# Six places in a two-block transformer kernel where the order of the helper engines' work is changed

## The edit

Six reorderings; no arithmetic is added or taken away, and no DMA.

1. First attention head: VectorE makes the first low half after `pre(0)` as before, the second only after the probabilities of head 0.
2. End of HGRN2: `gate(8)` moves behind `join` and the last copy of scores; `gate(9)` behind one weight block; the four copies and squares come ahead of `gate(2)` and the silu.
3. Merged quarters: VectorE makes the low part of quarter k-1 first and the weight block's low parts last in each round; ScalarE takes the quarter's high part ahead of the weight block's.
4. Convolution network's last trip: block r+4 is split around `end` of step 9, and the first half of r+5 moves ahead of `early` of step 10, on both engines.
5. Value transposes: groups 8 and 9 take feature half 0 of both token halves and wait for two blocks of v; groups 10 and 11 take feature half 1 and wait for four.
6. Bonus: the product of r, k and r_k comes ahead of `lows("lora2")`; `lows("mem2_v", 0, 1)` ahead of two of the page-wide products.

```diff
@@ TensorE, turn_tokens
-        b, c0 = q % 4 // 2, q % 2 * 4
+        b, c0 = (q % 4 // 2, q % 2 * 4) if q < 8 else (q % 2, q % 4 // 2 * 4)
+        if q in (8, 10):
+            pe.wait_ge(s["u_evac"], SEG["rw_v"] + q - 6)
         if q == 8:
-            pe.wait_ge(s["u_evac"], SEG["rw_v"] + 4)
             pe.wait_ge(s["rw_centre"], 1)
@@ ScalarE, end of HGRN2
-        if i == len(HG_STEPS) - 2:
-            act.wait_ge(s["u_evac"], SEG["w_in"] + 40)
-            gate(8)
...
     join()
     take_scores(17)
+    act.wait_ge(s["u_evac"], SEG["w_in"] + 40)
+    gate(8)
+    highs("na_o", 1, 1)
     gate(9)
-    highs("na_o", 1, 1)
-    gate(2)
-    f(t.page[4], t.page[4], ACT.Silu).then_inc(s["hg_silu"], 1)
     for q in range(4):
...
         f(t.page[6][:, c], t.page[13][:, c], ACT.Square).then_inc(s["hg_sq"], 1)
+    gate(2)
+    f(t.page[4], t.page[4], ACT.Silu).then_inc(s["hg_silu"], 1)
@@ ScalarE, merged quarters
     for q in range(4):
-        highs("hg_o", q, 1)
         if q:
             operand_quarter("merged", t.page[10], t.page_r[11], q - 1)
+        highs("hg_o", q, 1)
@@ ScalarE, ffn0's last trip
                     high(blk[1], (1,))
+                    high(blk[2], (0,))
                     end(*step)
+                    high(blk[2], (1,))
+                    high(blk[2] + 1, (0,))
                     early(i * 2 + 2, i * 4 + 4, 0, False)
-                    high(blk[2])
                     continue
                 if last and fi == 0:
-                    high(blk[0], (0,))
                     late(*step)
@@ ScalarE, take_turned
-            b, half = q % 4 // 2, q % 2
+            b, half = (q % 4 // 2, q % 2) if q < 8 else (q % 2, q % 4 // 2)
@@ VectorE, attention
         pre(g0)
-        behind()
+        behind(0)
...
             if g > g0:
                 low_out(g - 1)
+            else:
+                behind(1)
...
-              lambda: lows("w_in", 17, 1))
+              lambda half: low(BLK["w_in"] + 17, (half,)))
@@ VectorE, merged quarters
     for k in range(4):
-        low(BLK["hg_o"] + k)
+        if k:
+            operand_quarter("merged", t.page[10], t.page_r[11], t.page_r[10], k - 1)
...
-        if k:
-            operand_quarter("merged", t.page[10], t.page_r[11], t.page_r[10], k - 1)
+        if k < 3:
+            low(BLK["hg_o"] + k)
     operand_quarter("merged", t.page[10], t.page_r[11], t.page_r[10], 3)
+    low(BLK["hg_o"] + 3)
@@ VectorE, ffn0's last trip
                     low(blk[1], (1,))
-                    end(i * 2 + 1, 1)
+                    low(blk[2], (0,))
+                    end(i * 2 + 1, 1, lambda: low(blk[2], (1,)))
+                    low(blk[2] + 1, (0,))
                     early(i * 2 + 2, 0)
-                    low(blk[2])
                     continue
                 if last and fi == 0:
-                    low(blk[0], (0,))
                     step(i * 2 + 2, i * 4 + 4, 0)
@@ VectorE, bonus
-    lows("lora2", n=1)
...
     ins.then_inc(s["rw_bonus_in"], 1)
+    lows("lora2", n=1)
     mixed("rw_v")
+    lows("mem2_v", 0, 1)
     link(tt(t.page[4], t.page[4], t.page[12], ALU.mult))
     tt(t.page[4], t.page[4], t.page[11], ALU.mult)
-    lows("mem2_v", 0, 1)
```

More of the change, by code:

```diff
@@ L2308, in ffn_residual, with attention @@
                 after(q)
-    def attention(g0, heads, scale, dst, between=None, behind=lambda: None):
+    def attention(g0, heads, scale, dst, between=None, behind=lambda half: None):
         def pre(g):
```

## What the kernel has to compute

```
u = h @ w_up;  u = sum(up[:, j:j + t] * conv_w[j] for j in range(3)) + conv_b
a, g = jnp.split(u, 2, axis=-1);  return (jax.nn.gelu(a) * g) @ w_down
```

## The kernel as it stood

| | before |
|---|---|
| median of 3 runs | 1946.26 us |
| the profiled execution, its own time | 1941.31 us |
| its span, first to last instruction | 1939.5 us |
| TensorE matmul busy | 1869.5 us, 96% of the span |
| VectorE, ScalarE, GpSimd busy | 1411.7, 1025.7 and 43.8 us (73%, 53%, 2%) |
| TensorE's granted clock, mean | 0.998 of full |
| DMA, mean | 162 GB/s |

### One profiled run, no edit

The page is one execution under the profiler, slowest core; times in us unless marked ns, Lnnn a source line. Parts: engine busy times, 40 slices in busy tenths (PEclk is TensorE's granted clock), DMA queues, the critical chain, the costliest instruction groups (busy, mean ns, idle before and its releaser), DMA issues.

```text
span 1939.5 us, 40494 instructions
## 1 busy us (share of the span) xinstructions
PE 1869.5 (96%) x16812; PEld 1770.1 (91%) x16812; DVE 1411.7 (73%) x1798; ACT 1025.7 (53%) x1375; POOL 43.8 (2%) x42
## 2 busy tenths in 40 slices
PE   7999998999999999999888999999999999999998
PEld 7998998899998899999887999999999999999997
DVE  6686579777777877798664757778777758658776
ACT  6565576755555444568532554445443575545443
POOL 0000000000000000000043000000000000000000
PEclk9999999999999999999999999999999999999999
DMA  6843333354554455544400435555555544534553
GB/s 231 249 165 138 115 145 115 116 208 164 186 184 163 152 195 177 187 158 153 150 27 3 174 109 195 178 190 179 190 195 177 190 175 154 191 113 177 192 192 112
DMA packets 52316, 313.38 MB, mean 162 GB/s; under 512 B 13536, under 2 KB 13792, under 8 KB 14944
## 3 DMA queue, kind: packets, MB, share of 16 engines
q1 hardware_dynamic: 51760, 308.42, 45.0%
q10 hardware_dynamic: 432, 3.15, 0.4%
HBM read 310.50 MB, written 1.05 MB: 161 GB/s over the span
## 4 chain that ended last, share of the span: by engine, by line
PE 58%; DVE 5%; ACT 1%; issue 1%; DVEq 0%; ACTq 0%
PE ps L309 29%; PE ps L373 15%; PE ps L376 8%; DVE wl L2195 2%; PE ps L841 1%; PE ps L856 1%; DVE pages L2783 1%; PE ps L1086 1%; ACT wh L1472 1%; DVE pages_r L2218 0%; PE ps L806 0%; PE ps L994 0%; PE ps L1151 0%; PE ps L1065 0%; DVE norm L2248 0%
## 5 line engine op out<-in xcount | busy, mean ns | idle before, releaser
L2195 DVE TENSOR_TENSOR wl<-raw,wh 128x1024 fp32r<-128x1024 f32 x576 | 688.2, 1224 | 361.5 <-ACT wh L1472 357.2
L1472 ACT ACTIVATE wh<-raw 128x1024 fp32r<-128x1024 f32 x575 | 588.1, 1051 | 299.5 <-PE ps L309 165.6
L309 PE MATMUL ps<-pages_r,wh 128*128 128x256 f32 x2480 | 542.5, 285 | 23.1 <-DVE wl L2195 17.0
L309 PE MATMUL ps<-pages_r,wl 128*128 128x256 f32 x1680 | 476.6, 284 | 0.0
L309 PEld LDWEIGHTS ps<-pages_r,wh 128*128 128x128 f32 x2480 | 420.4, 193 | 27.0 <-issue 13.6
L309 PE MATMUL ps<-norm_r,wh 128*128 128x256 f32 x2336 | 430.6, 285 | 1.7 <-DVE wl L2195 1.1
L309 PEld LDWEIGHTS ps<-norm_r,wh 128*128 128x128 f32 x2336 | 365.7, 192 | 5.0 <-issue 3.2
L373 PE MATMUL ps<-norm_r,wh 128*128 128x512 f32 x1408 | 354.6, 394 | 3.6 <-DVE wl L2195 1.7
L309 PE MATMUL ps<-norm_r,wl 128*128 128x256 f32 x1184 | 335.0, 283 | 0.0
L309 PEld LDWEIGHTS ps<-pages_r,wl 128*128 128x128 f32 x1680 | 323.8, 193 | 0.0
L373 PEld LDWEIGHTS ps<-norm_r,wh 128*128 128x128 f32 x1408 | 253.1, 189 | 50.7 <-issue 2.4
(11 more groups left out here) (338 smaller groups left out, 1783.0 us busy)
## 6 DMA issues: line engine op xcount, KB each, us to landing
raw<-in_stream SPq DMA_DIRECT2D x287, 1024.0 KB, 4.8
pages<-in_rpb SPq DMA_DIRECT2D x32, 64.0 KB, 5.7
pages<-in_mem SPq DMA_DIRECT2D x2, 512.0 KB, 6.7
raw<-in_stream SPq DMA_DIRECT2D x2, 512.0 KB, 8.8
x<-in_x SPq DMA_DIRECT2D x1, 1024.0 KB, 12.6
pages<-in_mem ACTq DMA_DIRECT2D x1, 1024.0 KB, 5.0
pages<-in_gmlp_b ACTq DMA_DIRECT2D x1, 1024.0 KB, 4.5
pages<-in_gmlp_w ACTq DMA_DIRECT2D x1, 1024.0 KB, 6.7
```

Source lines behind the costliest of these rows:

```text
L309: mm = pe.matmul(out, left, right, start=start and q == 0, stop=stop and q == 2, skip_group_check=True)
L1472: f(t.wh[(2 * b0 + hf) % PIECE_SLOTS][:], t.raw[b0 % 2][:, hf * 1024:(hf + 1) * 1024], ACT.Copy).then_inc(s["high_done"], 1)
L2195: tt(t.wl[i][:], t.raw[b0 % 2][:, hf * 1024:(hf + 1) * 1024], t.wh[i][:].bitcast(F32), ALU.subtract).then_inc(s["low_done"], 1)
```

## Timing with the edit

Change in run time: +0.13%.

| | before | after |
|---|---|---|
| median, 20 runs each | 1943.29 us | 1945.81 us |
| ratio, with its 95% interval | | 1.0013 (1.0007 to 1.0019) |
| the profiled execution, its own time | 1941.31 us | 1944.39 us |
| its span | 1939.5 us | 1942.6 us |
| TensorE's granted clock, mean | 0.998 | 0.994 |

What follows compares the result with a forecast made beforehand. TensorE was taken as busy nearly all the span, so only its waits could yield time. Six places summed to -0.69 us, the clock added 1.6, total +0.9: 1946.26+0.9 = 1947.2 us; own range 1945.5 to 1948.8, full range 1938.5 to 1951.5.

Steps and rivals of the forecast that it cites:

- Value transposes: Before the value transposes: TensorE's wait for the last block of v goes, covered by two groups; -1.63 us.
- Attention: First attention head: transposes start earlier, but the wait before `mix` still hangs on `pre(1)`; +0.15 us.
- HGRN2: End of HGRN2: values start 1.7 sooner, but the late silu holds VectorE and `hg_o` starts later; +2.75 us.
- Merged quarters: In `w_out`: the wait ahead of the third quarter goes, weight lows keeping about one microsecond of cover; -1.55 us.
- Convolution: Around ffn0's end: the wait before down block 8 goes, but r+5's load holds the outer taps; +0.37 us.
- Bonus: Before `rw_v`: earlier waits go, but its split stays behind the page-wide products, so it gains only 0.78 us.
- The clock: Before `hg_o`: the 4.2 us idle drops TensorE's clock to half, counted in full; +1.6 us.
- Rival C: Before `hg_o`, before `rw_v`, around ffn0's end: longer idles lower the clock, three stretches of 1.6; 1950.4 us; chance 0.15.
- A: At `hg_o`: the silu does not hold it; HGRN2 brings -1.72 and no clock loss; 1941.1 us; chance 0.14.
- B: All six places: all aimed waits go, none opens; -12.61, and -1.6 for the clock; 1932 us; chance 0.04.
- D: Value transposes and merged quarters: reordering does nothing, 1.63 and 1.55 don't come; +4.1 us in all; chance 0.05.

Runs made afterwards that it cites:

- x4: Kernel before with only the value transposes by halves and the merged quarters' lows first: -4.9 us, ratio 0.9975.
- x2: Kernel after with the silu right behind the two sigmoids, the sigmoid of page 2 later: -5.2 us to the kernel before, ratio 0.9973.
- x7: Kernel before with only the part on the convolution's last steps: +2.5 us, ratio 1.0013.
- x12: Kernel after with silu right behind the sigmoids and `rw_v`'s first low part early, all six parts in: -7.8 us to the kernel before, ratio 0.9960.
- x5: Kernel after with `rw_v`'s first low part ahead of the last page-wide products of the bonus: -2.5 us to the kernel before, ratio 0.9987.
- x1: Kernel before with only the HGRN2 part, the join ahead of two sigmoids on ScalarE: +5.4 us, ratio 1.0028.
- x3: Kernel before with only the bonus part: +1.9 us, ratio 1.0010.
- x9: Kernel after, unchanged, timed again beside the kernel with filling matmuls: +3.5 us to the kernel before, ratio 1.0018.
- x11: Kernel before with transposes, merged, repaired bonus and HGRN2 parts, plus second head's scores prepared before the second weight low at first attention head: -14.0 us, ratio 0.9928.
- x6: Kernel after plus matmuls nobody reads, 40 before `hg_o` and 26 before `rw_v`: +1.6 us to the kernel before, ratio 1.0008.
- x10: Kernel after with the same 66 filling matmuls, timed again beside the unchanged kernel after: +1.4 us to the kernel before, ratio 1.0007.

## Looking back

### Why the prediction came out as it did

**The six places** did what was worked out, step by step, as the rows of after and the table show.

- Value transposes: no wait at 973.80; that is 3.07 later than in the earlier trace rows, where the execution was 4.86 late at the border of 955 (0.2 + 2.4 + 0.3 + 1.9 in the table): -1.8 for -1.63, the bracket and the 0.2 on top of it. x4 shows about 0.9 more behind it, which the prediction did not look for.
- Attention: +0.1 for +0.15; the new short wait (0.60) and the longer one before `mix` (1.77) are there.
- HGRN2: silu at 361.67 for 361.5, products with the inverse root at 368.59 for 368.3, `hg_o` at 372.97, or 372.72 net of the 0.25 by which this execution is late there, for 372.75. The idle is 5.41, not 4.2, because TensorE ran out of work sooner: at 367.56, expected 368.5. Its four sums of squares (line 665) had stood behind ScalarE before, 0.76 and then 0.3 for each of three more, and now run through. x2 shows that the silu is the cause.
- Merged quarters: no wait in `w_out`, -1.55 forecast, 1.7 to 1.8 in x4; the cover of one microsecond for the weight lows held.
- Convolution: in the traces +0.2 to +0.4 for +0.37, by the load that ScalarE waited for and the taps at 600.04, 2.91 later where the whole execution is 2.6 late. The timed runs of x7 and x12 lie higher, and with them the number of falls.
- Bonus: `rw_v` 0.8 sooner for 0.78, by VectorE's splits at 942.49. x5 shows the cause, the place behind the products.

Without the clock these make -0.69 in the prediction.

**The step that was mis-sized is "The clock".** It charged one fall, before `hg_o`, 1.6, and said of longer idles only that they "are likelier to fall". Both long idles brought 0.50, in each of the two executions of the kernel after, and also where one of them stood alone (x1 and x5 `hg_o`, x2 and x3 `rw_v`). The cost was 4.3 in the first profile and, for 3.01 + 3.41 us of matmuls at 0.50, 2.8 in the second. With these in place of 1.6 the sum is +3.6 and +2.1; measured were +2.5 and +3.5, and the two falls at 1.6 each that end the prediction's own range give +2.5. Rival C was the right mechanism, at two of its places in both profiles. At its third, ffn0's end, the clock stayed at 1.00 in the first profile and fell in the second, behind an idle of 2.49, and the stretch cost 1.0 in place of 0.3. TensorE's timeline and the window behind it, x9:

```profile
617.78 3.19 PE L373 MATMUL ps<-norm_r,wh 128*128 128x512 f32 x8 [2.49 <-DVE norm_r L2269]
```
```profile
619.31:622.73 3.42, 3.42 (x13) 3.04 (x13) 3.16 (x5) 1.23 (x3) 0.00 (x0) 0.50 0.00 0
```

Its price of 1.6 per fall was near the lower end of what was paid behind a long idle, 1.3 to 2.75. The six places came out as worked out, within some tenths, and the clock was the one large error. That the forecast is off by 1.6 and not by the whole 2.7 of this error is partly luck: gains that it did not look for, such as the 0.9 behind the value transposes, work against it.

The Trainium skill, "TensorE: Matmul & The Clock Gate", section "Why this matters for your kernels", advises against long idle gaps between matmul bursts since the clock is halved after them. By that rule both idles were to be charged and not one; the traces agree, 0.50 behind 5.41 and 3.59 each time, and add that idles of 1.77 to 2.39 are followed by 0.50 in one execution and 1.00 in another.

**The other rivals.** A is out by x1 and x2. B is out as the change stands, yet its sum was to be had: x11 takes 14.0 us where B had 14.2, by other orders at three of the places and partly from idles that B did not count. D is out by x4.

### What to carry to other kernels

On an engine that works in written order, moving one step ahead charges every step that it pushes back: list the displaced steps with their consumers, and push back the one whose result is wanted last (here gate 2), never one that another engine waits for (here the silu). Waits of the matmul engine that are merely gathered are not neutral, since several short ones may leave the clock alone and one long one halves it for the work behind: take a wait away down to the next thing that would hold the engine, or leave it. Compare parts by stretches of the trace, aligned on the same instruction, before reading totals: here chance elsewhere was as large as a part's effect.

### What was not expected of the hardware

- The same idle can go either way. Before `mix`, idles of 1.77 and 1.78 were followed by 0.50 in x6 and x9 (the start differences grew by 3.2 and 1.6 from 128 to 203 us, by 0.1 in after) and by 1.00 in after and x10.
- In the recurrence, whose matmuls are small, the clock was 0.50 for 20.48 us in one execution, and the work took 6.2 us longer; other executions of kernels with the same code there had 0 to 14 us at 0.50.
- 66 matmuls put into idle time, far ahead of the recurrence, brought 3.9 us of idles ended by "issue" early in it, twice. Idles of this kind stand there in every kernel, and each of 0.5 us or more ends 1.2 to 1.7 us after 16 KB of "instruction" have landed: in a stretch of small matmuls TensorE seems to run out of program.
